# First tile multiplied from its high parts on, the last squares on two engines, and the output stores on two queues

### What is the reference?

```python
hn = rms_norm(h, g_norm)
proj = hn @ w_in
(aq, ak, av, bq, bk, bv, iq, ik, iw, cq, gate) = split(proj)
oa = sliding_window_sink_attention(aq, ak, av, sinks, rel_bias)
ob = indexed_sparse_attention(bq, bk, bv, iq, ik, iw, rel_bias)
mk, mv = split(rms_norm(mem, g_mem) @ w_mem_kv)
oc = memory_cross_attention(cq, mk, mv)
y = concat([oa, ob, oc]) * silu(gate)
h = h + y @ w_out
return rms_norm(h, g_final)          # h * rsqrt(mean(h*h) + EPS) * g_final
```

### What does the change do?

The first tick is multiplied part by part. For the first half of x, the four high x high products of the four heads start once the high part of the weights is there, then the four with the low part of x, then the four with the low part of the weights. One more identity matmul is put behind the warm-up, started by the first high part of x. At the end VectorE adds up the squares of the first three parts ahead of the last residuals, and squares the last 256 columns itself in a fused operation that starts from this sum; one operation then adds ScalarE's part and divides by D (EPS went into the earlier sum as EPS x D). SyncE issues three of the four stores, in this order (VectorE's first, ScalarE's first, VectorE's second), and ScalarE's own queue issues the store of columns 512 to 1023.

```diff
@@ sync
-            for i in range(2):
-                for first, done in ((0, s.fin_act), (1024, s.fin_dve)):
-                    cols = slice(first + 512 * i, first + 512 * i + 512)
-                    sp.wait_ge(done, i + 1)
-                    sp.dma_start(out[:, cols], out_s[:, cols]).then_inc(s.out_stored, 16)
+            for first, done, count in ((1024, s.fin_dve, 1), (0, s.fin_act, 1), (1536, s.fin_dve, 2)):
+                cols = slice(first, first + 512)
+                sp.wait_ge(done, count)
+                sp.dma_start(out[:, cols], out_s[:, cols]).then_inc(s.out_stored, 16)
             sp.wait_ge(s.out_stored, 64)
@@ scalar
-            for i in range(EARLY, len(FINAL)):
-                square_out(i)
+            square_out(EARLY)
             act.wait_ge(s.fin_ms, 1)
...
+            act.wait_ge(s.fin_act, 2)
+            act.dma_start(out[:, 512:1024], out_s[:, 512:1024]).then_inc(s.out_stored, 16)
@@ vector
+            dve.wait_ge(s.sq_out, EARLY)
+            dve.tensor_reduce(fin[:, 0:1], fssq[:, 0:EARLY], AX.X, ALU.add).then_inc(s.fin_sum, 1)
+            dve.wait_ge(s.fin_sum, 1)
+            dve.tensor_scalar(fin[:, 1:2], fin[:, 0:1], 1.0, EPS * D, ALU.mult, ALU.add).then_inc(s.fin_sum, 1)
             for i in range(EARLY, len(FINAL)):
                 residual(i)
-            dve.wait_ge(s.sq_out, len(FINAL))
-            dve.tensor_reduce(fin[:, 0:1], fssq[:, :], AX.X, ALU.add).then_inc(s.fin_sum, 1)
-            dve.wait_ge(s.fin_sum, 1)
-            dve.tensor_scalar(fin[:, 0:1], fin[:, 0:1], 1.0 / D, EPS, ALU.mult, ALU.add).then_inc(s.fin_ms, 1)
+            a, z = FINAL[-1][0:2]
+            dve.wait_ge(s.h_ready, len(FINAL))
+            dve.wait_ge(s.fin_sum, 2)
+            dve.tensor_tensor_reduce(fin_junk[:, a:z], h_res[:, a:z], h_res[:, a:z], 1.0, fin[:, 1:2], ALU.mult, ALU.add,
+                                     fssq[:, EARLY + 1:EARLY + 2]).then_inc(s.fin_sum, 1)
+            dve.wait_ge(s.fin_sum, 3)
+            dve.wait_ge(s.sq_out, EARLY + 1)
+            carry()
+            dve.tensor_scalar(fin[:, 0:1], fssq[:, EARLY + 1:EARLY + 2], fssq[:, EARLY:EARLY + 1], 1.0 / D, ALU.add, ALU.mult)\
+               .then_inc(s.fin_ms, 1)
@@ tensor, keys(n)
-                for fs in ((0,), (1,)) if k == 0 else ((0, 1),):
-                    pe.wait_ge(s.x_low, 1 if fs == (0,) else k + 2)
+                if k == 0:
+
+                    heads = [slice(P * h, P * h + P) for h in range(BH)]
+                    pe.wait_ge(s.w_high, 1)
+                    for h, cols in enumerate(heads):
+                        pe.matmul(bank[2 * h], hi[:, cols], hn_hi[:, 0, 0, :], start=True, stop=False)
+                    pe.wait_ge(s.x_low, 1)
+                    for h, cols in enumerate(heads):
+                        pe.matmul(bank[2 * h], hi[:, cols], hn_lo[:, 0, 0, :], start=False, stop=False)
+                    pe.wait_ge(s.w_low_dve, DVE_LOWS[1])
+                    for h, cols in enumerate(heads):
+                        pe.matmul(bank[2 * h], lo[:, cols], hn_hi[:, 0, 0, :], start=False, stop=False)
+                for fs in ((1,),) if k == 0 else ((0, 1),):
+                    pe.wait_ge(s.x_low, k + 2)
@@ tensor, main
             for _ in range(WARM):
                 pe.matmul(bank[7][:, 0:P], ident[:, :], ident[:, :], start=True, stop=True)
+            pe.wait_ge(s.x_high, 1)
+            pe.matmul(bank[7][:, 0:P], ident[:, :], ident[:, :], start=True, stop=True)
             for n in range(TICKS):
...
-                else:
+                elif n > 0:
                     pe.wait_ge(s.w_low_dve, DVE_LOWS[n + 1])
```

### What did one profiled run look like?

One profiled execution on the slowest core, in us unless ns is written; L12 is line 12 of the kernel. 1 busy time (PEld: TensorE's weight loads), 2 busy tenths in 40 slices (PEclk: granted clock), 3 DMA queues, 4 the chain that ended last, 5 costly groups with the idle time before them and its releaser, 6 DMA issues.

```text
span 471.9 us, 6242 instructions; the slowest of 8 cores (464.3 to 471.9 us)
## 1 busy us (share of the span) xinstructions
PE 447.7 (95%) x2218; PEld 374.8 (79%) x2218; DVE 337.0 (71%) x630; ACT 270.5 (57%) x407; POOL 100.3 (21%) x50
## 2 busy tenths in 40 slices
PE   6999999999999999999999799979998989999992
PEld 6888888898877888888888678858897977888871
DVE  2597746271369999999999795465965574588893
ACT  4757745161366566666584485436763534577872
POOL 0000000008004566665654540430000000000000
PEclk9999999999999999999999899979999999999997
DMA  7678862533157999999799879871159436789912
GB/s 200 169 228 256 228 172 92 138 108 89 46 178 239 300 304 326 306 293 293 243 296 253 270 190 229 227 235 56 44 151 263 155 98 184 278 270 295 353 73 89
DMA packets 36474, 96.95 MB, mean 205 GB/s; under 512 B 4636, under 2 KB 6940, under 8 KB 36444
## 3 DMA queue, kind: packets, MB, share of 16 engines
q1 hardware_dynamic: 35724, 94.45, 66.2%
q10 hardware_dynamic: 720, 2.11, 1.5%
HBM read 94.97 MB, written 1.58 MB: 205 GB/s over the span
## 4 chain that ended last, share of the span: by engine, by line
PE 76%; DVE 8%; DMA 5%; ACT 4%; issue 3%; SPq 1%; POOL 1%; ACTq 0%; DVEq 0%
PE bank L1230 23%; PE bank L1234 22%; PE bank L1232 22%; DMA w_raw<-w_stream 4%; DVE w_lo L930 4%; PE bank L1263 3%; PE bank L1338 2%; ACT w_hi L651 2%; PE bank L1386 2%; DMA gT<-gains 1%; POOL w_lo L601 1%; SPq L542 1%; PE bank L1374 1%; DVE W L1017 1%; DVE W L1012 1%
## 5 line engine op out<-in xcount | busy, mean ns | idle before, releaser
L651 ACT ACTIVATE w_hi<-w_raw 128x512 fp32r<-128x512 f32 (+2 forms) x141 | 111.7, 798 | 86.6 <-PE bank L1234 51.4
L930 DVE TENSOR_TENSOR w_lo<-w_raw,w_hi 128x512 fp32r<-128x512 f32 (+2 forms) x119 | 105.6, 899 | 58.0 <-ACT w_hi L651 57.5
L1230 PE MATMUL bank<-w_hi,hn_hi 128*128 128x512 f32 (+2 forms) x304 | 107.3, 387 | 3.3 <-POOL w_lo L601 2.5
L1232 PE MATMUL bank<-w_lo,hn_hi 128*128 128x512 f32 (+2 forms) x304 | 104.2, 377 | 0.0
L1234 PE MATMUL bank<-w_hi,hn_lo 128*128 128x512 f32 (+2 forms) x304 | 104.0, 376 | 0.0
L1230 PEld LDWEIGHTS bank<-w_hi,hn_hi 128*128 128x128 f32 x304 | 57.5, 191 | 15.6 <-POOL w_lo L601 3.4
L1232 PEld LDWEIGHTS bank<-w_lo,hn_hi 128*128 128x128 f32 x304 | 58.1, 191 | 11.2 <-issue 1.0
L1234 PEld LDWEIGHTS bank<-w_hi,hn_lo 128*128 128x128 f32 x304 | 58.0, 191 | 10.5
L601 POOL TENSOR_TENSOR w_lo<-w_raw,w_hi 128x1024 fp32r<-128x1024 f32 (+1 forms) x22 | 51.9, 2358 | 62.2 <-ACT w_hi L651 43.6
L1230 PE MATMUL bank<-hn_hi,w_hi 128*128 128x512 f32 x128 | 40.8, 395 | 2.1 <-DVE w_lo L930 2.1
L1234 PE MATMUL bank<-hn_hi,w_lo 128*128 128x512 f32 x128 | 40.8, 395 | 0.0
(11 more groups left out here) (193 smaller groups left out, 717.5 us busy)
## 6 DMA issues: line engine op xcount, KB each, us to landing
w_raw<-w_stream SPq DMA_DIRECT2D x57, 512.0 KB, 5.9
w_raw<-w_stream SPq DMA_DIRECT2D x81, 256.0 KB, 4.9
x_raw<-x_turned SPq DMA_DIRECT2D x15, 512.0 KB, 6.9
w_raw_own<-w_stream SPq DMA_DIRECT2D x14, 512.0 KB, 5.8
w_raw_out<-w_stream SPq DMA_DIRECT2D x12, 512.0 KB, 5.9
w_raw_early<-w_stream SPq DMA_DIRECT2D x9, 512.0 KB, 5.9
w_raw_idx<-w_stream SPq DMA_DIRECT2D x5, 512.0 KB, 6.2
xn_raw<-mem_rows ACTq DMA_DIRECT2D x4, 512.0 KB, 4.4
```

The source lines that it names most:

```text
L651: act.activation(w_hi[:, n % NW, 0:w], raw, ACT.Copy).then_inc(s.w_high, 1)
L930: dve.tensor_tensor(dst, raw, hi.bitcast(F32), ALU.subtract).then_inc(s.w_low_dve, 1)
L1230: pe.matmul(d, hi, r, start=start, stop=False)
L1232: pe.matmul(d, hi, r, start=False, stop=False)
```

### How fast was the old version?

| what | us |
|---|---|
| time, median of 3 runs | 478.02 (477.27 to 492.11) |
| time of the profiled execution | 474.64 |
| its span, slowest core (core 3) | 471.9 |
| spans of the other cores | 464.3 to 471.1 |
| TensorE matmuls busy | 447.7 (95%) |
| VectorE busy | 337.0 (71%) |
| ScalarE busy | 270.5 (57%) |
| GpSimd busy | 100.3 (21%) |

### Faster or slower?

The kernel now needs 3.3% more time.

The changed kernel took 491.98 us (median of 6 runs, 489.41 to 506.23), the kernel before beside it 477.64 us (median of 6, 473.83 to 492.11). The ratio is 1.033, with a 95% interval of 1.028 to 1.037: slower. The ratio rests on three of the six changed executions, in each of which two neighbouring pairs of cores, one on each die, had the stretch at a lower clock that is described next (the three others had one to three such pairs, spread unevenly over the dies), and on executions of the kernel before that, by their times of 473.8 to 478.0 us, had none.

A forecast was written before the change was run, and what follows sets the result against it. TensorE, busy for nearly all of the span between start and tail, was taken to carry an earlier start to the end. From 478.0 us, 1.0 (start), 1.4 (clock) and 0.5 (tail) came off: 475.1 us, range 473.5 to 477.7.

The forecast's parts named there:

- TensorE starts 1.0 us earlier: Start: with the weights' high part first, TensorE begins at about 7.24 instead of 8.24 us; 1.0 us off, all on the path.
- The fall to 0.50 for 3 us behind the first products goes away, 1.4 us more: First tile, from 9.5 us: 8 matmuls take 0.23 instead of 0.43 us, some 1.4 us off; given 60%.
- The reading that idleness brings it: Start: 2.08 us of TensorE idleness causes the clock's fall; cut into two pieces of about half a microsecond, it brings none.
- The tail gives 0.5 us: Behind the last matmul: last small sum starts 0.25 us earlier, first store waits 0.25 us less; nothing counted for fewer issues.
- An earlier start is carried to the end, and the sum is 475.1 us: Between start and tail TensorE is busy nearly throughout, its few waits on buffers it frees itself; 478.0 us becomes 475.1.
- the 1.5 us of start and tail: The forecast without the clock's part: 1.0 us at the start and 0.5 in the tail, giving 476.5 us.
- the 2.9 us of the whole sum: All three terms off 478.0 us: 1.0 for the start, 1.4 for the clock, 0.5 for the tail.
- The strongest way to the other side: the clock falls all the same, 479 us: Clock falls at 7.5 us and again inside the first tile, adding 1.5 us; fourth store lands late; no own chance given.

### Why was the prediction wrong?

The main cause of the measured outcome is a stretch of about 160 us in which the granted TensorE clock of a neighbouring pair of cores stands at 0.81 of the full one. All six timed executions of the changed kernel had it on at least one pair, and the slowest core sets the time: in the profiled execution cores 2 and 3 had it and ended at 487.6 and 482.6 us, the six others at 462.6 to 469.6 us. The kernel before has the same stretch, but, judged by their times (490.04 and 492.11 us), only in two of the six executions that gave its 477.64 us. That this stretch made the difference is shown; why it struck the changed kernel more often in these executions is open, as told below.

Point by point:

- *TensorE starts 1.0 us earlier.* Right in kind, a little large. It was read off a core where the first product came 1.02 us behind the high part of the weights; so it was on four of the eight cores of that trace, and on the other four it was 0.78 us. In the changed kernel core 1, which kept its clock, began at 6.65 us with the high part of the weights, 0.7 us ahead of their low part. Core 4 began at 5.62 us but then waited 2.73 us for a low part of x, so the early start was not carried on everywhere. With the start part of the change alone the cores that kept their clock took 467.4 us on average, against 468.7 in the kernel before; that is 1.3 us for the whole of the start, uncertain by 0.7.
- *The fall to 0.50 for 3 us behind the first products goes away, 1.4 us more.* Not borne out. It was read off the slowest core of one trace, where a matmul of 128x512 started every 0.43 us at 0.50; the traces give the clock as a share only, so 1.2 GHz is no reading of it, and what they show are these 512 columns every 0.43 us, 1.2 per ns. And only three of the eight cores of that trace had the fall. The reading that idleness brings it fits them: these three had idled 2.08 to 2.52 us ahead of their first product, the five others at most 1.81. But the change did not end the idleness: in its trace core 0 idled 1.56 and 0.61 us and core 4 2.73 us inside the first tile, and both fell to 0.50. In three traces with the early start and the extra matmul 5 of 24 cores had the fall, in three with the old start 7 of 24; without the cores that went to 0.81 instead it is 5 of 14 and 7 of 22. Nothing shows that this step gave anything.
- *The tail gives 0.5 us.* Right: from the first of the last two residuals to the end of the span it was 8.63 us and is 8.11, on average over the eight cores of a trace of each kernel. With the tail part alone the cores that kept their clock were 0.7 us faster, uncertain by 0.6.
- *An earlier start is carried to the end, and the sum is 475.1 us.* This is the step that failed. It took 478.0 us as the kernel's time and put any fall of the clock behind the first microseconds at nothing. In the one trace of the kernel before, the clock indeed fell only for 3 to 7 us at a time there (granted 1.00 from 16 to 180 us on its slowest core, 0.99 from 180 to 300, 0.97 from 300 to 400). But the kernel's own three times (478.02, 477.27, 492.11) had shown that one execution in three took 14 us more. With the stretch in 26 of its 44 executions, the kernel before itself has a median of 485.9 us. What was measured in place of the nothing: a core with one such stretch took 487.0 us on average, one without 468.3, and the changed kernel's time of 491.98 us is set by such cores. Where the clock kept out of the stretch, the cores of the changed kernel were 1.7 us faster in 14 executions (467.1 against 468.7 us, uncertain by some 0.5). That is near the 1.5 us of start and tail, and not the 2.9 us of the whole sum. The only changed execution without the stretch took 471.6 us, where 18 executions of the kernel before without it took 475.7 us on average; one execution is too few to read 4 us from.
- *The strongest way to the other side: the clock falls all the same, 479 us.* The clock was the right suspect, and the fall to 0.50 behind a wait inside the first tile did come, on core 4. But it was not what set the time: that was 0.81 for 162 us instead of 0.50 for 3 us. At 0.81 a matmul of 128x512 started every 0.26 us instead of every 0.23 us, and core 2 was 18.8 us behind core 1 at 143 us and 24.1 us behind it at the last residual. Core 3, with a stretch as long, ended 19.3 us behind core 1, and core 0, without one, 6.3 us, so the last few microseconds of core 2's lag have other sources, which were not looked into.

Does the change bring the stretch? The counts lean that way, and no more. Over all executions that list their cores, 24 of 56 pairs had it with the change and 34 of 152 with the kernel before; dealt out at random, a difference of that size is a matter of 0.5%. But half of the 24 come from the six executions that raised the question; the eight that followed had it in 12 of 32 pairs, and that difference is a matter of 13%. The four kernels with the new order in the first tile and ten warm-up matmuls that were run after the first six executions had it in 36 of 96 pairs, those with the old first tile in 51 of 208, a matter of 3%. How TensorE comes into its first products seems to matter: on the changed kernel, no warm-up gave 4 of 20 pairs (484.6 us), three more warm-up matmuls in place of the extra one 13 of 20 (496.4 us). On the kernel before, four more warm-up matmuls left the share at 8 of 32, but they closed the gap ahead of the first product on half of the cores only. That it takes both, the closed gap and the earlier products, fits these counts and is only argued. With the tail part alone 9 of 24 pairs had it, though nothing before its last microseconds had changed, so a count of 24 is too small to put a share on any one part. And a time or a mean clock does not say whether a pair had the stretch from the first tiles on or only from some 275 us on, as one pair of four did in the trace with three more warm-up matmuls and the only pair of the trace with four more on the kernel before.

The measured times of 491.98 and 477.64 us, 3.0% apart, compare six of six executions with the stretch to two of six; over all executions it is 13 of 14 to 26 of 44, and the medians, 493.0 and 485.9 us, lie 1.5% apart. So the draw of the first executions made the difference look about twice as large as all of them together do.

### What carries over to other kernels?

Where a program runs, as this one, on all 8 cores with TensorE busy for 95% of the span, a median of a few executions can be decided by which of them had a pair of cores at 0.81 (here 484.2 us or more with such a pair, 471.6 to 478.0 us without); look at the granted clock of every core and every execution first, count, and compare the cores at full clock with each other for what an edit of a microsecond or two has given. A spread such as 477.3 to 492.1 us in the times before is part of the forecast: if the more frequent of two outcomes may change, the range has to hold both. And smoothing the way of TensorE into its dense work may be no pure gain: the changed kernel with the longer warm-up was the one with the stretch on the most pairs, 13 of 20. A question that a first count has raised is best answered by a new count.

### What did the runs show of the hardware?

- The granted clock has a level of 0.81 between 0.50 and 1.00, and it comes to two neighbouring cores together (0-1, 2-3, 4-5, 6-7), never to one of them alone, in 368 pairs of 92 executions.
- It lasted 158.5 to 162.6 us in all the traces (a piece of 3.4 us at 0.50 within it included, where there was one), and began at one of two places: 11.0 to 15.3 us, in the first tiles, or 273.6 to 276.1 us. On core 2 of the changed kernel it ended at 173.7 us with TensorE busy without a break on both sides (23.00 of the 23 us before 173, 6.00 of the 6 us behind 174). Over all executions, 194 cores with a mean clock of 0.92 or 0.93, as one such stretch gives, had spans of 480 to 495 us (mean 487.0), 18 cores with 0.87 some 502 us, and 20 cores with 0.81 to 0.85 spans of 509 to 526 us. A mean of 0.81 to 0.82, on 12 of these, leaves hardly any room for time at full clock, so there the level must have been in force for nearly the whole span.
- In ten traces of eight cores with a warm-up, a pair in which either core fell to 0.50 for 3.4 us (once 6.8) in the first microseconds behind the warm-up never had the level of 0.81 from the start on (0 of 15 pairs); of the pairs without such a fall 11 of 25 had. The short fall costs 1.4 us by the steps of the kernel before's matmuls in it (seven of 0.43 instead of 0.23 us), the stretch at 0.81 some 19 us by the mean spans (487.0 against 468.3 us).
